# Expert weights of a mixture-of-experts layer: gate and up pieces of one matrix each, in 16 KB runs

### What is the reference?

```python
h = layer_norm(x, ln_in_g, ln_in_b)
z = h @ w_in                      # 2048 x 4096; recurrent unit and convolution follow
...
h = layer_norm(ALPHA * h + mix @ w_out, ln1_g, ln1_b)
# top-1 group of 4, then top-2 of its 8 experts, per token
for g in range(4):                # 8 experts each, 32 in all
    a = silu(einsum("btd,edf->btef", h, w_gate[g])) * einsum("btd,edf->btef", h, w_up[g])
    y += einsum("btef,efd->btd", a * w_full[:, :, g, :, None], w_down[g])
out = layer_norm(ALPHA * h + y, ln2_g, ln2_b)
```

### Which lines change?

A piece of gate and up is now half of one matrix instead of a quarter of both. The rows are laid out so that a partition holds 16 consecutive rows of the matrix: half 0 is its first 8, half 1 its last 8. A load of a piece is one transfer of 2 MB with 16 KB in one run per partition, at a pitch of 32 KB; a down piece is also one transfer of 2 MB, of two 8 KB runs per partition. A pair of slots holds the same rows of gate and up. For seats of 32 and 64 tokens TensorE waits for both slots of a pair, multiplies them together as before, and releases both after the second quarter. For seats of 128 tokens it multiplies the gate piece of a pair and releases it, then the up piece. The loads made early, during the output projection, are whole pieces. The overflow path follows in the same way.

```diff
--- before.py
+++ after.py
@@ -60,10 +60,12 @@
 PAIRS = HALF // CHUNK
 OUT_CHUNKS = D // CHUNK
 GU_PIECES = 4
+QUARTERS = 4
 DOWN_PIECES = 2
-KP = KD // GU_PIECES
+KP = KD // QUARTERS
+KH = KD // 2
+FREED = 5
 PIECES = GU_PIECES + DOWN_PIECES
-QUARTERS = 4
 ROUNDS = 8
 FIRST_SLOT = 4
 END_BANKS = (4, 5, 6, 7, 0, 1, 2, 3)
@@ -349,10 +351,11 @@
         out_v = out.rearrange("b (t p) d -> (b t) p d", p=P)
         w_in_v = io["w_in"].rearrange("l (k p) c -> (l p) k c", p=P)
         w_out_v = io["w_out"].rearrange("l (k p) c -> (l p) k c", p=P)
-        w_gate_v = io["exp_w_gate"].rearrange("l g e (q p k) f -> (l g e) q p k f", p=P, k=KP)
-        w_up_v = io["exp_w_up"].rearrange("l g e (q p k) f -> (l g e) q p k f", p=P, k=KP)
-        w_down_v = io["exp_w_down"].rearrange("l g e (h c p) d -> (l g e) h c p d", p=P, c=2)
-        gu_slot = [ring[:, s, :].rearrange("p (w k f) -> p w k f", w=2, k=KP) for s in range(RING)]
+        w_gate_v = io["exp_w_gate"].rearrange("l g e (p h k) f -> (l g e) h p k f", h=2, k=KH)
+        w_up_v = io["exp_w_up"].rearrange("l g e (p h k) f -> (l g e) h p k f", h=2, k=KH)
+        w_down_v = io["exp_w_down"].rearrange("l g e (h c p) d -> (l g e) h p c d", p=P, c=2)
+        gu_slot = [ring[:, s, :].rearrange("p (k f) -> p k f", k=KH) for s in range(RING)]
+        gu_half = {s: ring[:, s:s + 2, :].rearrange("p w (k f) -> p w k f", k=KH) for s in range(0, RING, 2)}
         down_slot = [ring[:, s, :].rearrange("p (c d) -> p c d", c=2) for s in range(RING)]
         raw_slot = [w_raw[:, s, :].rearrange("p (k c) -> p k c", k=KD) for s in range(RAW)]
 
@@ -380,11 +383,11 @@
 
         def by_piece_row(v):
 
-            return v.rearrange("p (q m k) -> p q m k", q=GU_PIECES, k=KP)
+            return v.rearrange("p (m k) -> p m k", k=KD)
 
         def by_piece_step(v):
 
-            return v.rearrange("p (q k m) -> p q m k", q=GU_PIECES, k=KP)
+            return v.rearrange("p (k m) -> p m k", k=KD)
 
         def gu_out(x, slots):
 
@@ -410,35 +413,20 @@
                     sp.wait_ge(params_here, 16 * 10)
                 load_chunk(i, w_in_v[:, :, c:c + CHUNK])
 
-            def load_gu(s, q, expert, w):
-
-                view = (w_gate_v, w_up_v)[w]
-                src = view[expert, q] if isinstance(expert, int) else view[bass.ds(expert, 1), q].rearrange("o p k f -> (o p) k f")
-                sp.dma_start(gu_slot[s][:, w], src).then_inc(arrived[s], 16)
-
-            def load_down(s, q, expert, c):
-
-                src = w_down_v[expert, q, c] if isinstance(expert, int) else w_down_v[bass.ds(expert, 1), q, c].rearrange("o p d -> (o p) d")
-                sp.dma_start(down_slot[s][:, c], src).then_inc(arrived[s], 16)
-
             def load(s, j, expert):
 
-                for half in range(2):
-                    if j < GU_PIECES:
-                        load_gu(s, j, expert, half)
-                    else:
-                        load_down(s, j - GU_PIECES, expert, half)
-
-            early_halves = 2 * (RING - MIX_SLOTS)
+                view, at = ((w_gate_v, w_up_v)[j % 2], j // 2) if j < GU_PIECES else (w_down_v, j - GU_PIECES)
+                src = view[expert, at] if isinstance(expert, int) else view[bass.ds(expert, 1), at].rearrange("o p k f -> (o p) k f")
+                sp.dma_start((gu_slot if j < GU_PIECES else down_slot)[s], src).then_inc(arrived[s], 16)
+
             for n in range(OUT_CHUNKS):
                 load_chunk(len(in_cols) + n, w_out_v[:, :, n * CHUNK:(n + 1) * CHUNK])
                 if n == 2:
 
                     sp.wait_ge(lru_done, PAIRS)
                     sp.wait_ge(conf_done, 1)
-                if n >= 2:
-                    for half in range(n - 2, n - 1 if n < OUT_CHUNKS - 1 else early_halves):
-                        load_gu(FIRST_SLOT + half // 2, half // 2, 0, half % 2)
+                for j in {3: (0,), 5: (1,), 7: (2, 3)}.get(n, ()):
+                    load(FIRST_SLOT + j, j, 0)
 
             for x, (u, slots, lane, last, rank) in enumerate(SEATS):
                 expert = x
@@ -462,7 +450,7 @@
                     else:
                         before_x, before_j = (k - RING) // PIECES, (k - RING) % PIECES
                         if before_j < PIECES - 1:
-                            sp.wait_ge(piece_used, (PIECES - 1) * before_x + before_j + 1)
+                            sp.wait_ge(piece_used, FREED * before_x + (before_j + 1 if before_j == GU_PIECES or SEATS[before_x][1] == P else before_j // 2 * 2 + 2))
                         else:
                             sp.wait_ge(y_done, copies_before(before_x + 1))
                     load(s, j, expert)
@@ -478,7 +466,7 @@
                 for j, s in enumerate(ITEM_SLOTS):
                     load(s, j, expert)
 
-            sp.wait_ge(piece_used, (PIECES - 1) * (EXPERTS - 1))
+            sp.wait_ge(piece_used, FREED * (EXPERTS - 1))
             sp.dma_start(gain2, io["ln2_g"][0].partition_broadcast(P)).then_inc(gain_here[2], 16)
             sp.dma_start(shift2, io["ln2_b"][0].partition_broadcast(P)).then_inc(gain_here[2], 16)
             sp.wait_ge(items_ready, 1)
@@ -793,7 +781,7 @@
                 width = F * slots // P
                 if x + 1 < EXPERTS:
                     take_place(x + 1)
-                act.wait_ge(piece_used, (PIECES - 1) * x + GU_PIECES)
+                act.wait_ge(piece_used, FREED * x + GU_PIECES)
                 nc.scalar.activation(sig[:, 0:width], gu_out(x, slots)[:, 0:width], ACT.Silu).then_inc(silu_done, 1)
                 if more:
                     take_quarter(u + 1, 0)
@@ -1532,13 +1520,17 @@
                 cols = slice(lane * slots, (lane + 1) * slots)
                 for k in range(KP):
                     kk = q * KP + k
+                    kh = kk % KH
                     for b in range(n):
                         of = slice(b * F // n, (b + 1) * F // n)
-                        if n > 1:
-                            ins = mm(out_[b * slots:(b + 1) * slots, 0:2 * F // n], xg[:, kk, cols], gu_slot[slot][:, :, k, of], kk == 0, kk == KD - 1)
-                        else:
-                            for w in range(2):
-                                ins = mm(out_[:, w * F:(w + 1) * F], xg[:, kk, cols], gu_slot[slot][:, w, k, :], kk == 0, kk == KD - 1)
+                        ins = mm(out_[b * slots:(b + 1) * slots, 0:2 * F // n], xg[:, kk, cols], gu_half[slot][:, :, kh, of], kk == 0, kk == KD - 1)
+                return ins
+
+            def gate_or_up(slot, half, w, out_):
+
+                for k in range(KH):
+                    kk = half * KH + k
+                    ins = mm(out_[:, w * F:(w + 1) * F], xg[:, kk, :], gu_slot[slot + w][:, k, :], kk == 0, kk == KD - 1)
                 return ins
 
             def turn_hid(slots):
@@ -1566,7 +1558,7 @@
 
                     k = PIECES * x + j
                     s = (k + FIRST_SLOT) % RING
-                    pe.wait_ge(arrived[s], 32 * (k // RING + 1))
+                    pe.wait_ge(arrived[s], 16 * (k // RING + 1))
                     return s
 
                 if x == 0:
@@ -1575,11 +1567,19 @@
 
                     pe.wait_ge(xg_copied, (u + 1) * QUARTERS)
                 for q in range(GU_PIECES):
-                    s = here(q)
+                    if q % 2 == 0:
+                        s = here(q)
+                        here(q + 1)
                     if x == 0:
 
                         pe.wait_ge(xg_copied, q + 1)
-                    gate_up(s, q, lane, slots, gu_out(x, slots)).then_inc(piece_used, 1)
+                    if slots < P:
+                        ins = gate_up(s, q, lane, slots, gu_out(x, slots))
+                        if q % 2:
+                            ins.then_inc(piece_used, 2)
+                    elif q % 2 == 0:
+                        for w in range(2):
+                            gate_or_up(s, q // 2, w, gu_out(x, slots)).then_inc(piece_used, 1)
                     if x == 0 and q < 2:
                         for later in ((1, 2), (3,))[q]:
                             gather(0, later)
@@ -1638,11 +1638,14 @@
                 def here(j):
 
                     s = ITEM_SLOTS[j]
-                    pe.wait_ge(arrived[s], i * 32 + 32 * (PIECES * EXPERTS // RING + 1))
+                    pe.wait_ge(arrived[s], i * 16 + 16 * (PIECES * EXPERTS // RING + 1))
                     return s
 
-                for q in range(GU_PIECES):
-                    ins = gate_up(here(q), q, 0, SLOTS, psum[:, 0, :])
+                for q in range(QUARTERS):
+                    if q % 2 == 0:
+                        s = here(q)
+                        here(q + 1)
+                    ins = gate_up(s, q, 0, SLOTS, psum[:, 0, :])
                 ins.then_inc(i_gu, 1)
                 pe.wait_ge(i_place, i + 1)
                 pe.wait_ge(i_hid, i + 1)
```

### What did one profiled run look like?

How to read it: one execution, slowest core, us unless ns; L and a number is a source line. 1 busy time by engine, 2 the same in 40 slices (tenths; PEclk the granted TensorE clock), 3 DMA queues, 4 the chain that set the end, 5 groups by cost and what they waited for, 6 DMA issues and landing times.

```text
span 1367.0 us, 19755 instructions
## 1 busy us (share of the span) xinstructions
PE 1075.5 (79%) x8444; PEld 643.1 (47%) x8444; DVE 519.5 (38%) x941; ACT 255.1 (19%) x370; POOL 267.5 (20%) x90
## 2 busy tenths in 40 slices
PE   3899977899959986999688865756699968896661
PEld 2899976899833432453242421422245424242220
DVE  7898898720472131103334111222201311222116
ACT  4334546832411100010010100100001001010001
POOL 6588754568620000000000000000000000000002
PEclk8899998999969998999899988888899999998886
DMA  9365543187819999999999999999999999999992
GB/s 276 116 194 183 164 148 123 62 288 275 354 69 383 413 420 421 421 421 420 420 420 421 421 420 421 421 421 420 421 420 421 408 421 421 421 421 420 421 412 85
DMA packets 107459, 465.86 MB, mean 341 GB/s; under 512 B 7015, under 2 KB 56615, under 8 KB 57063
## 3 DMA queue, kind: packets, MB, share of 16 engines
q1 hardware_dynamic: 105840, 459.30, 83.9%
q0 software_dynamic: 960, 5.03, 1.1%
q10 hardware_dynamic: 567, 0.21, 0.1%
HBM read 462.42 MB, written 2.10 MB: 340 GB/s over the span
## 4 chain that ended last, share of the span: by engine, by line
PE 38%; SPq 28%; DMA 16%; DVE 12%; issue 3%; ACT 2%; POOL 1%; DVEq 0%; ACTq 0%
PE psum L1336 37%; SPq L417 18%; SPq L422 9%; DMA ring<-in_exp_w_up 8%; DMA ring<-in_exp_w_down 6%; DVE psum L954 2%; DVE act_lo L905 1%; DMA w_raw<-in_w_out 1%; POOL w_lo L546 1%; DVE region L1197 1%; DVE scratch L949 1%; DVE act_lo L1009 1%; ACT w_hi L620 1%; ACT turned L781 1%; DVE scratch L954 1%
## 5 line engine op out<-in xcount | busy, mean ns | idle before, releaser
L1336 PE MATMUL psum<-ring,turned 128*32 128x256 f32 (+2 forms) x3584 | 364.0, 456 | 109.5 <-DMA ring<-in_exp_w_up 101.8
L1197 DVE TENSOR_TENSOR region<-region,psum 128x512 f32<-128x512 f32 x256 | 160.1, 681 | 541.0 <-PE psum L1336 541.0
L1336 PEld LDWEIGHTS psum<-ring,turned 128*32 128x32 f32 (+2 forms) x3584 | 149.3, 124 | 325.6 <-DMA ring<-in_exp_w_up 159.5
L546 POOL TENSOR_TENSOR w_lo<-w_raw,w_hi 128x2048 fp32r<-128x2048 f32 x48 | 222.7, 4647 | 106.7 <-ACT w_hi L620 106.6
L1336 PE MATMUL psum<-ring,rows 128*32 128x512 f32 (+2 forms) x1024 | 186.9, 698 | 51.5 <-DMA ring<-in_exp_w_down 48.0
L581 POOL TENSOR_TENSOR region<-region,ring 128x1152 f32<-128x1152 f32 x1 | 3.2, 3200 | 950.0 <-ACT region L844 950.0
L1336 PEld LDWEIGHTS psum<-ring,rows 128*32 128x32 f32 (+2 forms) x1024 | 49.2, 129 | 153.3 <-issue 93.8
L620 ACT CAST w_hi<-w_raw 128x2048 fp32r<-128x2048 f32 x48 | 91.1, 1903 | 151.8 <-PE psum L1336 143.2
L1336 PE MATMUL psum<-rows,turned 32*128 32x512 f32 (+2 forms) x512 | 102.1, 670 | 0.8 <-ACT rows L807 0.8
L1336 PEld LDWEIGHTS psum<-turned,scaling 128*128 128x128 f32 x704 | 85.3, 197 | 32.0 <-issue 23.5
L1336 PE MATMUL psum<-turned,scaling 128*128 128x128 f32 x704 | 92.4, 286 | 5.9 <-ACT turned L781 4.7
(11 more groups left out here) (205 smaller groups left out, 742.8 us busy)
## 6 DMA issues: line engine op xcount, KB each, us to landing
ring<-in_exp_w_gate SPq DMA_DIRECT2D x128, 1024.0 KB, 25.0
ring<-in_exp_w_up SPq DMA_DIRECT2D x128, 1024.0 KB, 26.9
ring<-in_exp_w_down SPq DMA_DIRECT2D x128, 1024.0 KB, 26.0
w_raw<-in_w_in SPq DMA_DIRECT2D x16, 2048.0 KB, 8.9
w_raw<-in_w_out SPq DMA_DIRECT2D x8, 2048.0 KB, 8.8
rows<-in_x SPq DMA_DIRECT2D x2, 1024.0 KB, 6.4
scratch<-in_ln_in_g POOLq DMA_DIRECT2D x1, 1024.0 KB, 9.1
scratch<-in_ln_in_b POOLq DMA_DIRECT2D x1, 1024.0 KB, 11.6
```

Source lines behind the costliest of these rows:

```text
L546: nc.gpsimd.tensor_tensor(split_part(w_lo, j), raw_part(j), split_part(w_hi, j), ALU.subtract).then_inc(w_lo_ready, 1)
L1197: V.tensor_tensor(dst, dst, psum[:, bank, :], ALU.add).then_inc(added, 1)
L1336: return nc.tensor.matmul(dst, lhs, rhs, start=first, stop=last)
```

### How fast was the old version?

| what | value |
|---|---|
| median of 3 runs | 1365.31 us |
| profiled execution, its own time | 1368.74 us |
| its span | 1367.0 us |
| TensorE busy | 1075.5 us (79% of the span) |
| VectorE busy | 519.5 us (38%) |
| DMA, mean over the span | 341 GB/s, 465.86 MB |
| queue q1 (SyncE's) | 459.30 MB, 83.9% of 16 engines' span |
| TensorE waits for in_exp_w_up, one group | 101.8 us of idle time |
| granted clock | 0.913 |

### What was expected?

From about 410 to 1333 us the kernel was taken as bound by the stream of expert weights. 1365.3 - 10 (rate) + 5 to 6 (start and wide experts) = about 1360 us, 8 in 10 between 1350 and 1371.

### What happened to the run time?

Run time went up by 1.3%.

The changed kernel took 1382.6 us (median of 6 runs, 1380.93 to 1387.31) against 1367.15 us of the kernel before, measured beside it: a ratio of 1.0126, with a 95% interval of 1.0108 to 1.0144. The forecast was 1360 us with a range to 1371, so the kernel is 15.5 us slower where a gain of some 5 us was forecast. The trace after is of the slowest of these six executions (1387.31 us); the trace before is of one of 1368.74 us.

The account below looks back on a forecast made before the run.

Parts of the forecast that it names:

- a slot freed some 4 us later costs nothing, except around the two 128-slot experts, where I allow 0 to 2 us: Ring releases after the start: the queue is deep enough (share 1.01) that later releases cost only 0 to 2 us.
- The reordered gate half keeps a release every 2 MB there: Around the two 128-slot experts: the reordered gate half still releases every 2 MB; 0 to 2 us allowed there.
- The rate: Weight stream: 16 KB runs and fewer, larger transfers save 7.5 to 11 us on gate and up; 10 us taken off.
- The line through the 1 KB and 8 KB runs: DMA engine time per run: 0.0371 ns a byte plus 8 ns a run, so 16 KB runs take 1.2% off.
- the half per cent added for fewer and larger transfers: Weight stream: fewer and larger transfers may save as much as another 0.5%.
- The loss by the 32 KB pitch: Gate and up loads: 16 KB runs at a 32 KB pitch read no faster than 1 MB of unbroken memory.
- the strongest way to the other side: Weight stream: no faster reads, only late releases remain, giving 1373 us; slower by over 0.5% had chance 0.17.
- The late releases: Ring slots in the 1373 us case: 5 us lost at the start and 2 to 3 us at the wide experts.
- The start: First ring refill: both slots come free after the second quarter, so the DMA loses 2 MB, 5 us at 421 GB/s.

### Why was the prediction wrong?

**Main cause.** The change makes the kernel slower, 1382.6 us against 1367.15, because its waits and releases of ring slots, and its order of work in the two seats of 128 tokens (the widest of the 32 turns in which the experts run), let the stream of expert weights run dry; the larger loads are a gain. With the new loads alone put into the kernel before, it took 1361.2 us; with the waits, releases and order alone, and its old loads, 1388.9 us, beside 1367.6 us of the kernel before. Some 14.3 us of that loss belong to the 128-token seats: with one scatter round (eight small matmuls that bring the result of the expert before back into token order) moved to between gate and up, and the gate matmuls begun on the gate slot alone, the changed kernel took 1368.3 us.

**The step that failed: "a slot freed some 4 us later costs nothing, except around the two 128-slot experts, where I allow 0 to 2 us".** The slots meant are the 8 of the ring that holds the weights, 2 MB each; the two experts sit in the 128-token seats. Measured, these two seats cost 14.3 us of their own. With pairwise waits and releases in the narrower seats alone, put into the kernel before, it took 1374.7 us, 6.9 us more, and the stream was dry for 3.2 and 4.6 us behind the two wide seats. The reason given was that the DMA share of 1.01 shows a deep queue. It shows only that the queue was not empty. How near it came to empty was to be read elsewhere: the kernel before moved 413 GB/s instead of 421 from 1050 to 1100 us, behind the second 128-token seat, so it was short of loads for 1 us already, at a share of 1.01; and its gate loads issued there landed after 13.3 us in the median, where it is 25.0 us over the whole run. A 128-token seat keeps TensorE for 53 us, in which the stream could fill 10.8 slots (4.9 us each) while the seat frees its own six. So the ring fills up and the stream comes to wait for slots, and from then on each microsecond by which a slot comes free later is a microsecond of dry stream; this is argued from these counts. The changed kernel was at 317 GB/s in that window, 12.7 us dry.

**"The reordered gate half keeps a release every 2 MB there" was true and not enough.** The sentence is about the 128-token seats, and there each 2 MB of gate or up is released after its 16 matmul records as before. What was missed is what else the loop of quarters held. With two quarters' work done at its first step, the two scatter rounds, which had 7 us of a quarter's matmuls ahead of each, follow one another, and the second waits for VectorE's adds: 3.76 us instead of 1.14. TensorE's granted clock falls to 0.50, its 1.2 GHz level, in the last microsecond of these 8 small matmuls spread over 3.76 us and stays there until 1047 us, 6 us in all, and the next 32 records take 16.51 us instead of 13.97. The seat grew from 53.0 to 59.4 us. With one scatter round put between gate and up the first seat took 53.7 us and the kernel 1375.0 us, 7.6 us under the changed one. How much of that is the wait's and how much the clock's was not tried apart. The Trainium skill, "TensorE: Matmul & The Clock Gate", Part 1, lists these two levels of the clock and says that activity releases the throttle; the 0.50 behind a stretch of thin activity agrees.

**The wait for a pair at the seat's start was not priced at all.** The changed kernel starts a 128-token seat when gate and up have both landed. With TensorE waiting for the gate slot alone there it took 1377.3 us, 5.3 us less. The later start costs because the seat's releases hang on it and come later too.

**The rate was right, and its worth a little too high.** The forecast took 10 us off, 7.5 to 11 of them for gate and up. The line through the 1 KB and 8 KB runs gives 1.2% of 613 us, 7.4 us; the half per cent added for fewer and larger transfers rested on no row, and with it the sum is 10.4 and not 11 us. The stream rose from 421 to 425 GB/s, 1.0%, which is 9 us of 920; the loads alone brought 6.4 us by the medians and 8.9 us by the spans of the profiled executions (1367.0 and 1358.1). The loss by the 32 KB pitch, named as the strongest way to the other side at 1373 us, did not come. The late releases that it went with did, at nearly three times their price of 7 to 8 us (21.3 us with the waits, releases and order alone). The Trainium skill, "DMA: Bandwidth & Descriptors", Specifications, puts the fabric's ceiling at 435 GB/s and a limit of memory at about 358 GB/s for a core; the measured 425 GB/s is below the first and well above the second, so the second did not bind this single core.

**The start was right.** Forecast: 5 us, for 2 MB not moved while the first slot waits for the second quarter. Measured in the traces: first refill at 411.17 us instead of 402.75, and 1.8 MB less moved by 500 us, 4.3 us at 425 GB/s. No run had the start alone.

**Summed.** Forecast: -10 for the rate, +5 to 6 for the start and the seats. By the runs: -6.4 for the loads, +6.9 for pairs in the narrow seats (the start among it), +14.3 for the 128-token seats, together +14.8 of the measured 15.5 us, each term known to about 2 us.

### What carries over to other kernels?

A stream that is the bound wants its slots back early, and a busy share of 1.0 says nothing of how much reserve stands behind it: look for the stage in which the consumer is slower than the stream, and ask in that stage how long the ring lasts (here 8 slots of 4.9 us against a seat of 53 us). Larger transfers are worth having (1.0% of rate here) only as long as the unit of waiting and releasing does not grow with them; here pairs of slots cost 6.9 us in the narrow seats and 5.3 us at the start of the wide ones, about twice the 6.4 us that the loads gave. When a loop's steps are merged, follow the small work that was spaced by them: two scatter rounds that follow one another cost 7.6 us in two places, through a second round of 3.76 us instead of 1.14 and 32 matmul records of 16.5 us instead of 14.0 behind it.

### What did the runs show of the hardware?

- One core read weights at 420 to 421 GB/s in unbroken pieces of 1 MB with 8 KB per partition, and at 424 to 426 GB/s in 2 MB transfers, where two thirds of the bytes came in 16 KB runs at a 32 KB pitch. Which share of the 1% is the run's length and which the transfer's size was not tried.
- In both 128-token seats of the changed kernel eight small matmul records, which waited in turn for VectorE's adds of 0.68 us each, took 3.6 to 3.8 us, though TensorE counts as busy in them. The granted clock fell to 0.50 by their end and stayed there for 6 us (1041 to 1047 us in the second seat). With one scatter round moved, so that they waited for nothing, the 32 records behind them took 14.0 us in both seats.
- In that kernel the second seat began behind 1.86 us of waiting for a load, and TensorE had been busy for 0.56 us of the 2 us from 1012 to 1014 us. The clock was at 0.50 from 1016 to 1018 us, and the first 16 records took 8.80 us instead of 7.13.
